# A two-batch encoder layer on eight cores: an earlier q weight load, two q tiles ahead of the left tile's transposes, and several smaller moves of work and waits

## The chip, the cores and the metric

The kernel runs on the 8 NeuronCores of one Trainium2 chip. The time is the device time in microseconds of the slowest core, from the start of the program to its end. Each core computes 128 of the 1024 output tokens (two sequences of 512), and the cores never talk to each other: neighbouring tokens that a core needs are read and recomputed by it. So the time is that of whichever core comes last.

## The reference, cut to what matters

```python
def encoder_layer(x, ...):
    h = x @ w_in
    q, k, v, f = jnp.split(h, [Q_COLS, Q_COLS + KV_COLS, Q_COLS + 2 * KV_COLS], axis=-1)
    attn = windowed_gqa(q, k, v, rel_table, sink)       # |q-k| <= 128, 8 heads, 2 kv heads
    four = fourier_mix(f, w_f)                          # Re(DFT2) per group of 128, then a map per group
    mix = jnp.concatenate([rms_norm(attn, g_attn), rms_norm(four, g_four)], axis=-1) @ w_o
    x = layer_norm(ALPHA * x + mix, ln1_g, ln1_b)
    x = layer_norm(ALPHA * x + conv_ffn(x, w_up, conv_w, conv_b, w_down), ln2_g, ln2_b)
    return x

def encode(x, ln_in_g, ln_in_b, ...):
    x = layer_norm(x, ln_in_g, ln_in_b)                 # then the one encoder_layer
```

The width is 1024, the inner width of the feed-forward part 2816. Both inputs are (1, 512, 1024) in float32.

## The kernel before, in words

Every engine has its own program, written out by hand in `build` (SyncE, GpSimd, TensorE, VectorE, ScalarE), and the programs meet in semaphores: `wait_ge` ahead of an instruction, `then_inc` behind one. Nothing reorders them, so what stands behind a waiting instruction on its engine waits too. SyncE issues all large loads on one queue, in the order in which they are written (L251 to L265): token tiles of x (`load_x`), q weights in four parts (`load_q`), k and v weights in four parts (`load_kv`), the rest.

**First stage (0 to 37 us).** A core loads its own 128 tokens (tile 1), its left neighbours (tile 0), its right ones (tile 2) and the far ones (tile 3), and four single rows, `x_ends`. For a tile, VectorE takes the statistics (`tile_stats`, L747), GpSimd the reciprocal root (`scale_of`, L327), and VectorE (L760) and ScalarE (L1099) normalise half of it each. TensorE transposes it (`window`, L437), and VectorE (L766) and ScalarE (L1105) bring the result from PSUM to `xnT` with gain and shift (`window_out`). `q_part(k)` (L444) multiplies the k-th 128 rows of the q weights with the own tokens: 4 matmuls, each shown as two instructions. k and v are computed in split precision: `xn_high` (L1119, ScalarE) rounds a tile of `xnT` to float32r, `xn_low` (L796, VectorE) takes the rest, the same is done for the weights (`kv_high` L1124, `kv_low` L801), and TensorE sums high by high, high by low (`with_high`, L463, L464) and low by high (`with_low`, L469). GpSimd adds up pairs of token tiles for the transform over positions (`add_pair`, L334, a tensor of 1024 columns). Where TensorE would be idle, `keep_warm` (L417) multiplies a constant: `WARM_OWN` times behind the own tile's transposes.

**Second stage (37 to 62 us).** Logits, softmax, the transform over positions (L504), then `through_four` (L548, L549, L552): the projection to the Fourier groups with weights that ScalarE and VectorE split into `wf_hi` (L1163) and `wf_lo` (L834) meanwhile, between the copies `z_high` and `z_low` of the transform's result. `rows_turned` (L534) transposes the two halo rows of the softmax. GpSimd adds up `xn_sum` (L366), which is read only at L627.

**Third stage (62 to 95 us).** Both parts are normalised with `w_o` centred by VectorE (L949). `project(m, part)` (L643) is the output projection, in two halves: part 0 for the attention half, part 1 for the Fourier half. The Fourier half's result is taken out of PSUM by VectorE (`mixT`, L966), squared by ScalarE (L1229), summed by GpSimd (`part_squares`, L382) and TensorE (`token_sums`, L599), and comes back as a row of scales (`token_rows`, L607) with which VectorE multiplies the half (L938). `project(m, 1)` waits for that.

**Fourth stage (95 us to the end).** 22 steps of up-projection (L713), convolution, gate, and down-projection (L723 to L725), then the last normalisation, split by columns: VectorE does the first 832 and ScalarE with GpSimd the last 192 (`OUT_COLS`, `ACT_COLS`).

The lines that set the order of the first stage on TensorE are few:

```python
            window(0)
            keep_warm(WARM_OWN, 1)
            window(1)
            pe.wait_ge(xnT_ends, 3)
            for k in range(3):
                q_part(k)
            window(2)
            for k in range(3, KT):
                q_part(k)
```

`window(i)` is of tile `TILE_ORDER[i]`: own, left, right. Its second half waits for ScalarE's normalised half.

Of the kernel before, what the change touches and what calls it, by code (L numbers as in the profile page):

```python
# [51 lines left out]
WARM_ENDS, WARM_START, WARM_OWN, WARM_SUMS = 17, 2, 8, 3  # L52
# [8 lines left out]
OUT_COLS = ((0, 512), (512, 832))  # L61
ACT_COLS = slice(832, D)
# [10 lines left out]
def build(nc, x, ends, early, setup, dft, bias, halo_row, w_q, w_kv, w_four, w_o, w_up, w_dn, ln2, y):  # L73
# [116 lines left out]
    with ExitStack() as ctx:  # L190
        ps = ctx.enter_context(nc.psum_tensor("ps", [P, 8, 512], F32))

        def sem(name):
# [12 lines left out]
        const_set, stats_done, var_ready, rstd_ready, nmr_ready, x_norm_act, x_norm_dve, ends_ps, xT_ps, xnT_act, xnT_dve, xnT_ends, xn_hi_out, xn_lo_out, wkv_hi_out, wkv_lo_out, pair_sum, pair_diff = [sem(n) for n in (  # L206
            "const_set", "stats_done", "var_ready", "rstd_ready", "nmr_ready", "x_norm_act", "x_norm_dve", "ends_ps", "xT_ps", "xnT_act", "xnT_dve", "xnT_ends",
            "xn_hi_out", "xn_lo_out", "wkv_hi_out", "wkv_lo_out", "pair_sum", "pair_diff")]
# [29 lines left out]
        def _(sp):  # L238
# [12 lines left out]
            load_x(0)  # L251
            load_x(2)
            for i in range(4):
                load_q(i)
# [59 lines left out]
        def _(pool):  # L314
# [47 lines left out]
            pool.wait_ge(xnT_ends, 3)  # L362
            for k in range(1, KT):
                if k > 1:
                    pool.wait_ge(xn_sums, k - 1)
                pool.tensor_tensor(xn_sum[:], xnT[:, 0, HALO:HALO + T] if k == 1 else xn_sum[:], xnT[:, k, HALO:HALO + T], ALU.add).then_inc(xn_sums, 1)  # L366
# [46 lines left out]
        def _(pe):  # L413
# [36 lines left out]
            keep_warm(WARM_OWN, 1)  # L450
            window(1)
            pe.wait_ge(xnT_ends, 3)
            for k in range(3):
                q_part(k)
            window(2)
            for k in range(3, KT):
                q_part(k)
# [79 lines left out]
            for h in range(FIRST_HEADS):  # L537
                weights_turned(h)
            pe.wait_ge(z_lo_out, KT - 1)
            rows_turned()  # L540
# [97 lines left out]
            def project(m, part):  # L638
                bank, col = WO_PLACES[m]
                for k in range(4 * part, 4 * part + 4):  # L640
                    if m == 0:
                        pe.wait_ge(wo_centred, k + 1)
                    last = pe.matmul(ps[:, bank, col:col + T], wo[:, k, m * P:(m + 1) * P], mixT[:, k, :], start=k == 0 and col == 0,  # L643
                                     stop=k == KT - 1, skip_group_check=True)
                return last
# [12 lines left out]
            project(3, 0)  # L658
            pe.wait_ge(tok_var_ready, 1)
            pe.wait_ge(part_sums, 2 * (GRP - 1))  # L660
            token_sums(sq_sum[:], ones[:, 0:1], True, True).then_inc(ss_ps, 1)
            project(4, 0)
            project(5, 0)
            token_rows(1)
            for m in range(6, KT):
                project(m, 0)
# [13 lines left out]
            keep_warm(WARM_SUMS, 2)  # L680
            pe.wait_ge(b_up_out, 1)
# [60 lines left out]
        def _(dve):  # L742
# [33 lines left out]
            window_out(0, *WINDOW_PARTS[0])  # L776
# [5 lines left out]
            dve.tensor_tensor(xnT[:, :, KEYS:WIN], ends_of[:, :, 2:4], by_tile(V_LNIN_B, 2), ALU.add).then_inc(xnT_ends, 1)  # L782
            dve.wait_ge(halo_in, 16)
# [9 lines left out]

            def xn_low(k):
                dve.wait_ge(xn_hi_out, k + 1)
                dve.tensor_tensor(xn_lo[:, k, :], xnT[:, k, :], xn_hi[:, k, :].bitcast(F32), ALU.subtract).then_inc(xn_lo_out, 1)  # L796
# [5 lines left out]

            for k in range(KT):
# [160 lines left out]
            for g in range(FG):  # L964
                dve.wait_ge(four_ps, g + 1)
                dve.tensor_scalar(mixT[:, GRP + g, :], ps[:, 4 + g, 256:256 + T], vec(V_GMIX, GRP + g), None, ALU.mult).then_inc(four_gain, 1)  # L966
# [124 lines left out]
        def _(act):  # L1091
# [35 lines left out]
            for k in range(3):  # L1127
                xn_high(k)
# [98 lines left out]
            for g in range(FG):  # L1227
                act.wait_ge(four_gain, g + 1)
                act.activation(sq[:, GRP + g, :], ps[:, 4 + g, 256:256 + T], ACT.Square).then_inc(four_sq, 1)  # L1229

# [168 lines left out]
```

## Time and profile before

| | us |
|---|---|
| median of 2 runs | 225.99 (225.98 to 226.01) |
| the profiled execution's own time | 226.95 |
| its slowest core's span (core 3) | 224.8 |
| spans of the 8 cores | 223.8, 222.2, 223.9, 224.8, 223.7, 223.4, 223.3, 223.3 |
| busy on the slowest core: TensorE, VectorE, ScalarE, GpSimd | 214.2, 127.6, 103.2, 37.4 |

The profiled execution was 0.96 us longer than the median, and its time is 2.1 us more than its slowest core's span. TensorE is busy for 95% of the span, but the first 45 us are a chain through all engines, and the cores differ there: the spans lie 2.6 us apart.

### The profile page before, as it was taken

What the parts mean: (1) busy time and instruction counts of PE and PEld (TensorE: products, weight loads), DVE (VectorE), ACT (ScalarE), POOL (GpSimd) and SP (SyncE); (2) the same over time, 40 slices, a digit from 0 to 9 for tenths busy, and PEclk for the clock granted to TensorE, in tenths of its full rate; (3) what the DMA queues carried; (4) which work ended last, traced back from release to release, by engine and by line L of the source; (5) the groups of instructions that cost most, each with busy time, mean ns of one, the idle gap of its engine ahead of it and who ended that gap; (6) DMA issues with size and microseconds to landing.
All of it is one profiled execution on the core that took longest, in us unless ns stands there. A gap on an engine that the chain in (4) does not pass through costs nothing.

```text
span 224.8 us, 3913 instructions; the slowest of 8 cores (222.2 to 224.8 us)
## 1 busy us (share of the span) xinstructions
PE 214.2 (95%) x1476; PEld 200.5 (89%) x1476; DVE 127.6 (57%) x325; ACT 103.2 (46%) x240; POOL 37.4 (17%) x68
## 2 busy tenths in 40 slices
PE   8888999999999999999999999999999999999980
PEld 8787768989799999999999999999999999999960
DVE  3874955894069382594555555554444444445754
ACT  2476839844893315171334444444444443344410
POOL 3332099930210813100000000000000000000003
PEclk9999999988888888888888888888888888889997
DMA  5999990981699999999667877786678317000002
GB/s 178 241 296 371 355 302 32 373 309 64 195 280 318 346 344 342 332 303 338 238 239 263 278 284 246 254 287 262 260 261 311 111 30 251 3 0 0 4 0 93
DMA packets 9851, 50.56 MB, mean 225 GB/s; under 512 B 1236, under 2 KB 1508, under 8 KB 6760
## 3 DMA queue, kind: packets, MB, share of 16 engines
q1 hardware_dynamic: 9504, 50.14, 65.9%
q8 instruction: 12, 0.20, 0.4%
q10 hardware_dynamic: 328, 0.16, 0.3%
q14 instruction: 7, 0.06, 0.1%
HBM read 49.77 MB, written 0.52 MB: 224 GB/s over the span
## 4 chain that ended last, share of the span: by engine, by line
PE 83%; DMA 8%; DVE 3%; ACT 2%; SPq 2%; issue 1%; POOL 1%; POOLq 0%; DVEq 0%
PE ps L713 39%; PE ps L643 8%; DMA wkv<-in_w_kv 8%; PE ps L723 5%; PE ps L725 5%; PE ps L724 5%; PE ps L548 2%; PE ps L552 2%; PE ps L692 2%; PE ps L549 2%; PE ps L504 2%; PE ps L586 2%; PE ps L487 2%; PE ps L469 1%; SPq L244 1%
## 5 line engine op out<-in xcount | busy, mean ns | idle before, releaser
L713 PEld LDWEIGHTS ps<-x1T,wup 128*128 128x128 f32 x672 | 91.6, 218 | 1.7
L713 PE MATMUL ps<-x1T,wup 128*128 128x130 f32 x672 | 91.8, 303 | 0.0
L1237 ACT ACTIVATE wdn_hi<-wdn 128x1024 fp32r<-128x1024 f32 x22 | 23.1, 1055 | 53.2 <-PE ps L725 53.2
L1047 DVE TENSOR_TENSOR gated_lo<-gated,gated_hi 128x128 fp32r<-128x128 f32 x22 | 6.4, 292 | 50.9 <-ACT gated_hi L1270 50.9
L913 DVE TENSOR_TENSOR wdn_lo<-wdn,wdn_hi 128x1024 fp32r<-128x1024 f32 x22 | 26.8, 1219 | 0.0
L403 POOL TENSOR_TENSOR rstd<-ve,half_neg 128x1 f32<-128x1 f32 x1 | 0.6, 552 | 128.3 <-DVE ve L1068 128.3
L723 PE MATMUL ps<-wdn_hi,gated_hi 128*128 128x512 f32 x44 | 20.7, 470 | 0.0
L725 PE MATMUL ps<-wdn_hi,gated_lo 128*128 128x512 f32 x44 | 18.7, 424 | 0.0
L724 PE MATMUL ps<-wdn_lo,gated_hi 128*128 128x512 f32 x44 | 18.7, 424 | 0.0
L643 PE MATMUL ps<-mixT,wo 128*128 128x130 f32 x128 | 18.4, 310 | 0.0
L643 PEld LDWEIGHTS ps<-mixT,wo 128*128 128x128 f32 x128 | 17.6, 223 | 0.0
L1259 ACT ACTIVATE conved<-ps,par 128x128 f32<-128x128 f32 x42 | 16.7, 444 | 1.7 <-PE ps L713 1.7
L1029 DVE SCALAR_TENSOR_TENSOR conved<-ps,par,conved 128x128 f32<-128x128 f32 x42 | 14.5, 351 | 2.9 <-ACT conved L1259 1.9
L1264 ACT ACTIVATE conved<-conved 128x128 f32<-128x128 f32 x22 | 6.8, 310 | 14.6 <-DVE conved L1034 14.6
L1034 DVE SCALAR_TENSOR_TENSOR conved<-ps,par,conved 128x128 f32<-128x128 f32 x42 | 12.6, 342 | 0.0
L725 PEld LDWEIGHTS ps<-wdn_hi,gated_lo 128*128 128x128 f32 x44 | 9.3, 211 | 2.0
L723 PEld LDWEIGHTS ps<-wdn_hi,gated_hi 128*128 128x128 f32 x44 | 9.4, 213 | 1.3 <-issue 0.2
L724 PEld LDWEIGHTS ps<-wdn_lo,gated_hi 128*128 128x128 f32 x44 | 9.3, 212 | 1.0
L417 PE MATMUL ps<-mean_w 128*128 128x128 f32 x60 | 9.1, 315 | 1.0 <-POOL half_neg L316 1.0
L548 PE MATMUL ps<-ZT_hi,wf_hi 128*128 128x260 f32 x32 | 10.1, 320 | 0.0
L549 PE MATMUL ps<-ZT_lo,wf_hi 128*128 128x260 f32 x32 | 9.5, 303 | 0.0
L417 PEld LDWEIGHTS ps<-mean_w 128*128 128x128 f32 x60 | 8.6, 228 | 1.1 <-POOL half_neg L316 1.0
(172 smaller groups left out, 324.1 us busy)
## 6 DMA issues: line engine op xcount, KB each, us to landing
wup<-in_w_up SPq DMA_DIRECT2D x22, 1024.0 KB, 8.4
wdn<-in_w_dn SPq DMA_DIRECT2D x22, 512.0 KB, 5.9
wo<-in_w_o SPq DMA_DIRECT2D x1, 4096.0 KB, 15.4
xt<-in_x SPq DMA_DIRECT2D x4, 512.0 KB, 7.0
wq<-in_w_q SPq DMA_DIRECT2D x4, 512.0 KB, 12.1
wfour<-in_w_four SPq DMA_DIRECT2D x1, 2048.0 KB, 24.6
bias<-in_bias SPq DMA_DIRECT2D x2, 768.0 KB, 18.1
wkv<-in_w_kv SPq DMA_DIRECT2D x4, 256.0 KB, 16.6
```

What stands on the lines that cost most here:

```text
L417: pe.matmul(ps[:, bank, 0:P], mean_w[:], mean_w[:], start=True, stop=True)
L548: pe.matmul(out, wf_hi[:, k, cols], ZT_hi[:, k, :], start=k == 0, stop=False)
L549: pe.matmul(out, wf_hi[:, k, cols], ZT_lo[:, k, :], start=False, stop=False)
L643: last = pe.matmul(ps[:, bank, col:col + T], wo[:, k, m * P:(m + 1) * P], mixT[:, k, :], start=k == 0 and col == 0, stop=k == KT - 1, skip ...
L713: last = pe.matmul(ps[:, UP_BANKS[f % 3][part], 0:T], wup[s][:, k, part * P:(part + 1) * P], x1T[:, k, :], start=k == 0, stop=k == KT - 1)
L723: pe.matmul(out, gated_hi[:, f % 4, :], wdn_hi[h][:, cols], start=False, stop=False, skip_group_check=True)
L724: pe.matmul(out, gated_hi[:, f % 4, :], wdn_lo[s][:, cols], start=False, stop=False, skip_group_check=True)
L725: last = pe.matmul(out, gated_lo[:, f % 4, :], wdn_hi[h][:, cols], start=False, stop=f == FT - 1, skip_group_check=True)
L913: dve.tensor_tensor(wdn_lo[s][:], wdn[s][:], wdn_hi[f % HI_SLOTS][:].bitcast(F32), ALU.subtract).then_inc(w_lo, 1)
L1029: dve.scalar_tensor_tensor(out=conved[:, f % 3, part, :], in0=src[:, 0:P], scalar=taps[:, f, part, 0:1], in1=conved[:, f % 3, part, :], op ...
L1237: act.activation(wdn_hi[f % HI_SLOTS][:], wdn[s][:], ACT.Copy).then_inc(w_hi, 1)
L1259: act.activation(conved[:, f % 3, part, :], up_out(f, part)[:, 1:1 + P], ACT.Identity, bias=taps[:, f, part, 3:4], scale=taps[:, f, part, ...
```

## The change

The q weights' first part is loaded ahead of the right tile. TensorE does `q_part(0)` and `q_part(1)` behind the own tile's transposes and 3 instead of 8 constant multiplications, then the left tile's transposes, `q_part(2)` and `(3)`, the right tile's transposes and the other four. VectorE writes the four single rows into `xnT` ahead of the own tile instead of behind it, and rounds the tiles 0 and 1 of `xnT` to float32r itself. GpSimd starts `xn_sum` only when VectorE has written all of `wf_lo`. `rows_turned` waits for five of the low copies instead of seven. In the third stage ScalarE squares the Fourier half straight from PSUM and then scales it out of PSUM itself, `project(4, 0)` moves ahead of the token sums, `project(6, 0)` ahead of the token rows, and the multiplications that write over the Fourier results wait for them to be read. In the wait for the first layer norm's sums, one of three constant multiplications gives way to four short float32r ones. VectorE takes 32 more columns of the last step.

```diff
-WARM_ENDS, WARM_START, WARM_OWN, WARM_SUMS = 17, 2, 8, 3
+WARM_ENDS, WARM_START, WARM_OWN, WARM_SUMS, WARM_SHORT = 17, 2, 3, 2, 4
-OUT_COLS = ((0, 512), (512, 832))
-ACT_COLS = slice(832, D)
+OUT_COLS = ((0, 512), (512, 864))
+ACT_COLS = slice(864, D)
...
             load_x(1)
             load_x(0)
+            load_q(0)
             load_x(2)
-            for i in range(4):
+            for i in range(1, 4):
                 load_q(i)
...
             pool.wait_ge(xnT_ends, 3)
+            pool.wait_ge(wf_lo_out, KT)
             for k in range(1, KT):
...
             window(0)
             keep_warm(WARM_OWN, 1)
+            pe.wait_ge(xnT_ends, 3)
+            q_part(0)
+            q_part(1)
             window(1)
-            pe.wait_ge(xnT_ends, 3)
-            for k in range(3):
-                q_part(k)
+            q_part(2)
+            q_part(3)
             window(2)
-            for k in range(3, KT):
+            for k in range(4, KT):
                 q_part(k)
...
+            pe.wait_ge(z_lo_out, 5)
+            rows_turned()
             pe.wait_ge(z_lo_out, KT - 1)
-            rows_turned()
...
                 bank, col = WO_PLACES[m]
+                if part == 0 and m >= 4:
+                    pe.wait_ge(four_gain, m - 3)
...
             project(3, 0)
+            project(4, 0)
             pe.wait_ge(tok_var_ready, 1)
             pe.wait_ge(part_sums, 2 * (GRP - 1))
             token_sums(sq_sum[:], ones[:, 0:1], True, True).then_inc(ss_ps, 1)
-            project(4, 0)
             project(5, 0)
+            project(6, 0)
             token_rows(1)
-            for m in range(6, KT):
-                project(m, 0)
+            project(7, 0)
...
             keep_warm(WARM_SUMS, 2)
+            pe.wait_ge(w_hi, 1)
+            for i in range(WARM_SHORT):
+                pe.matmul(ps[:, 2, 0:T], wdn_hi[0][:, i * P:(i + 1) * P], wdn_hi[0][:, 512:512 + T], start=True, stop=True)
...
             dve.wait_ge(early_in, 16)
-            window_out(0, *WINDOW_PARTS[0])
             dve.wait_ge(ends_ps, 1)
             ...
             dve.tensor_tensor(xnT[:, :, KEYS:WIN], ends_of[:, :, 2:4], by_tile(V_LNIN_B, 2), ALU.add).then_inc(xnT_ends, 1)
+            window_out(0, *WINDOW_PARTS[0])
...
+            def xn_first_high(k):
+                dve.tensor_scalar(xn_hi[:, k, :], xnT[:, k, :], 1.0, None, ALU.mult).then_inc(xn_hi_dve, 1)
+
             def xn_low(k):
-                dve.wait_ge(xn_hi_out, k + 1)
+                if k < 2:
+                    dve.wait_ge(xn_hi_dve, k + 1)
+                else:
+                    dve.wait_ge(xn_hi_out, k - 1)
...
+            dve.wait_ge(xnT_ends, 3)
+            dve.wait_ge(xnT_dve, 3 * HALF_K)
+            for k in range(2):
+                xn_first_high(k)
             for k in range(KT):
                 xn_low(k)
...
-            for g in range(FG):
-                dve.wait_ge(four_ps, g + 1)
-                dve.tensor_scalar(mixT[:, GRP + g, :], ps[:, 4 + g, 256:256 + T], vec(V_GMIX, GRP + g), None, ALU.mult).then_inc(four_gain, 1)
             part_var(1)
...
             act.wait_ge(xnT_ends, 3)
-            for k in range(3):
-                xn_high(k)
+            xn_high(2)
             kv_high(0)
...
             for g in range(FG):
-                act.wait_ge(four_gain, g + 1)
+                act.wait_ge(four_ps, g + 1)
                 act.activation(sq[:, GRP + g, :], ps[:, 4 + g, 256:256 + T], ACT.Square).then_inc(four_sq, 1)
+            for g in range(FG):
+                act.activation(mixT[:, GRP + g, :], ps[:, 4 + g, 256:256 + T], ACT.Copy, scale=vec(V_GMIX, GRP + g)).then_inc(four_gain, 1)
```

## Rows read from the trace of the kernel before

**Rows 1.** Spans and mean granted TensorE clock of three cores.

```profile
core 2: 223.9 us, clock 0.860
core 3: 224.8 us, clock 0.862
core 5: 223.4 us, clock 0.855
```

**Rows 2.** Chain of waits, core 3 (start us, us, what).

```profile
4.71 16.94 DMA wkv<-in_w_kv
```

**Rows 3.** TensorE timeline, core 2: start us, us, engine, line, operation.

```profile
10.17 1.95 PE L417 MATMUL ps<-mean_w 128*128 128x128 f32 x16
12.98 1.09 PE L437 MATMUL ps<-eye,xt 128*128 128x128 f32 x8 [0.86 <-ACT xt L1099]
17.47 4.65 PE L444 MATMUL ps<-xnT,wq 128*128 128x130 f32 x40
24.83 1.69 PE L469 MATMUL ps<-xn_hi,wkv_lo 128*128 128x386 f32 x8
```

**Rows 4.** VectorE timeline, core 2.

```profile
10.59 1.37 DVE L766 TENSOR_SCALAR xnT<-ps,cst 128x128 f32<-128x128 f32 x4
15.53 0.54 DVE L760 TENSOR_SCALAR xt<-xt,mv,rstd 128x512 f32<-128x512 f32 x1
23.14 1.03 DVE L796 TENSOR_TENSOR xn_lo<-xnT,xn_hi 128x386 fp32r<-128x386 f32 x2 [0.26 <-ACT xn_hi L1119]
```

**Rows 5.** GpSimd timeline, core 2.

```profile
14.43 0.55 POOL L327 TENSOR_TENSOR rstd<-ve,half_neg 128x1 f32<-128x1 f32 x1 [2.78 <-DVE ve L751]
16.49 2.42 POOL L334 TENSOR_TENSOR xsum<-xt 128x1024 f32<-128x1024 f32 x1 [1.15 <-ACT xt L1099]
27.09 0.93 POOL L327 TENSOR_TENSOR rstd<-ve,half_neg 128x1 f32<-128x1 f32 x1 [8.18 <-DVE ve L751]
```

**Rows 6.** Core 5: issue of q's first part, its landing, VectorE and TensorE timelines.

```profile
L244 SPq DMA_DIRECT2D wq<-in_w_q x1: 430/430/430, 2.2 to 2.2; - x1
DMA to landing us min/median/max: 10.9/10.9/10.9
11.72 1.26 DVE L747 BATCH_NORM_STATS2 bn<-xt 128x6 f32<-128x512 f32 x2
24.16 1.68 PE L469 MATMUL ps<-xn_hi,wkv_lo 128*128 128x386 f32 x8
```

**Rows 7.** Core 2, second stage: timelines of VectorE, ScalarE, GpSimd, TensorE.

```profile
41.11 0.96 DVE L834 TENSOR_TENSOR wf_lo<-wfour,wf_hi 128x512 fp32r<-128x512 f32 x1
43.76 0.67 DVE L834 TENSOR_TENSOR wf_lo<-wfour,wf_hi 128x512 fp32r<-128x512 f32 x1
46.14 0.22 ACT L1173 ACTIVATE ZT_hi<-z_ends 128x8 fp32r<-128x8 f32 x1 [1.53 <-DVE z_ends L865]
41.04 4.66 POOL L366 TENSOR_TENSOR xn_sum<-xn_sum,xnT 128x130 f32<-128x130 f32 x6
45.21 0.42 PE L548 MATMUL ps<-ZT_hi,wf_hi 128*128 128x260 f32 x1
49.11 0.30 PE L548 MATMUL ps<-ZT_hi,wf_hi 128*128 128x260 f32 x1
50.31 0.30 PE L548 MATMUL ps<-ZT_hi,wf_hi 128*128 128x260 f32 x1
```

**Rows 8.** Core 2, third stage: timeline of TensorE.

```profile
70.94 2.31 PE L643 MATMUL ps<-mixT,wo 128*128 128x130 f32 x16
73.32 0.41 PE L599 MATMUL ps<-ones,sq_sum 128*65 128x1 f32 x4
```

**Rows 9.** Core 2, the end: timeline of GpSimd.

```profile
220.62 0.59 POOL L410 TENSOR_TENSOR acc<-acc,bias 128x192 f32<-128x192 f32 x1
```

**Rows 10.** Constant multiplications at the start, core 3: ns min/median/max, starts.

```profile
L417 PE MATMUL ps<-mean_w x7: 421/421/421, 1.6 to 2.9; 128*128 128x128 f32 x7
```

**Rows 11.** Core 3 by stretch: last three columns granted clock, DMA share, GB/s.

```profile
60.00:100.00 40.00, 39.93 (x307) 39.74 (x306) 24.77 (x63) 19.95 (x50) 9.90 (x22) 0.81 1.00 322
```

More of the change, by code:

```diff
@@ L204, in build @@
         dn_in = [sem(f"dn_in{s}") for s in range(DN_SLOTS)]
-        const_set, stats_done, var_ready, rstd_ready, nmr_ready, x_norm_act, x_norm_dve, ends_ps, xT_ps, xnT_act, xnT_dve, xnT_ends, xn_hi_out, xn_lo_out, wkv_hi_out, wkv_lo_out, pair_sum, pair_diff = [sem(n) for n in (
+        const_set, stats_done, var_ready, rstd_ready, nmr_ready, x_norm_act, x_norm_dve, ends_ps, xT_ps, xnT_act, xnT_dve, xnT_ends, xn_hi_dve, xn_hi_out, xn_lo_out, wkv_hi_out, wkv_lo_out, pair_sum, pair_diff = [sem(n) for n in (
             "const_set", "stats_done", "var_ready", "rstd_ready", "nmr_ready", "x_norm_act", "x_norm_dve", "ends_ps", "xT_ps", "xnT_act", "xnT_dve", "xnT_ends",
-            "xn_hi_out", "xn_lo_out", "wkv_hi_out", "wkv_lo_out", "pair_sum", "pair_diff")]
+            "xn_hi_dve", "xn_hi_out", "xn_lo_out", "wkv_hi_out", "wkv_lo_out", "pair_sum", "pair_diff")]
         k_ps, q_ps, v_ps, k_out, q_out, qh_out, v_zero, vT_out, v_rows, v_out, nsink_set, s_ps, logit_done, sink_col, ex_done, den_ready, p_ready = [sem(n) for n in (
```

## The prediction

> **What bounds the kernel now.** I read the spans of the cores first, then the chain of waits, then the timelines of the first 100 us, core by core, and the landings of the first loads. The time is 2.1 us more than the slowest span (226.95 against 224.8, core 3 [rows 1]). The unprofiled median, 225.99, answers to a span of 223.9, and that is what core 2 and nearly core 0 have. So I take core 3 of the profiled execution as a worse case than usual and make the sum on cores 2 and 5.
>
> From about 50 us on TensorE is always occupied, at a granted clock of 0.81 of 2.4 GHz [rows 11]; only removed stalls help there. Before, the cores differ. On core 3 the chain goes through the first k weights, 16.94 us from issue to landing, at 21.65 [rows 2]. On core 2 it goes through the own and left tiles: TensorE does 16 constant instructions from 10.17, idles 0.86 us, transposes the left tile from 12.98 and is then never short of work; the last five q tiles start at 17.47, the low-by-high products of k at 24.83 [rows 3]. VectorE's low copies of x end at 24.17, one step ahead of that [rows 4], so two engines nearly bind together. Core 5 started earlier, but its q weights landed only at 13.1 (issued 2.2, 10.9 to landing); its low-by-high products start at 24.16 [rows 6].
>
> **First stage, core 2.** Removing ten constant instructions takes 1.2 us off TensorE (1.95 for 16 [rows 3]). A q tile costs 0.93 at most (4.65 for five [rows 3]). The four single rows now go ahead of the own tile on VectorE. They take about 0.4 us, my estimate from nearly equal small instructions of the same timeline, so the first q tile can start at 10.59 + 0.4 + 0.34 = 11.35 [rows 4] if its weights are there. They take the right tile's place; on core 2 I expect them at 10.3 to 11.3. Two q tiles end at 13.2, the left tile's transposes (0.93) at 14.1 instead of 13.9. Two more q tiles end at 15.95. The right tile's statistics are no obstacle here: that tile lands about where q's first part did, 12.2, and VectorE comes to it at 12.6 anyway. VectorE's half is normalised at 16.07 [rows 4], the transposes end at 17.0, four q tiles at 20.6, against 21.9 before: 1.3 us earlier on TensorE.
>
> VectorE gets less. It is free for its two new rounding copies at about 18.0, but GpSimd's sum of two token tiles runs from 16.49 for 2.42 us [rows 5]. Do the two run together? GpSimd's small power took 0.55 at 14.43 and 0.93 at 27.09, when it began just behind an SBUF-to-SBUF subtraction of VectorE [rows 5]; and the first weight subtraction took 0.96 with GpSimd's sums beside it, 0.67 later [rows 7]. So I let the copies wait until 18.9. A copy of 386 columns costs 0.3 (bounds 0.2 and the 0.5 of a low copy, 1.03 for two [rows 4]). Two copies and eight low copies then end at 18.9 + 0.6 + 3.9 = 23.4 against 24.17. The weights' low parts follow, and k's low-by-high products start 0.8 us earlier, not 1.3. ScalarE gives two copies away and stays ahead.
>
> **First stage, core 5.** Here the right tile can't land before q's first part did, 13.1, where VectorE was ready for it at 11.72 [rows 6]. That is 1.4 us late. Statistics, the left tile's copies and the normalisation follow: 13.1 + 1.6 + 1.25 + 0.55 = 16.5, transposes to 17.4, q to 21.0 (21.2 before), and the sum on GpSimd lasts to 19.3. VectorE's low copies end at 23.8, 0.3 later than before; k's products start about 0.2 later. Core 5 was 0.5 us ahead of core 2 [rows 1] and becomes the slowest of the ordinary cores: 223.4 + 0.2 against 223.9 - 0.8. **The first stage is worth 0.4 us on the slowest core**, between -0.2 (all cores like core 5) and 1.3 (all like TensorE on core 2).
>
> **Second stage.** GpSimd's seven sums leave the time of the weight subtractions and run behind them; at 0.47 to 0.97 each they end 4 to 5 us later, still 5 us ahead of their reader. VectorE's first two subtractions fall from 0.96 to 0.67, 0.6 us in all [rows 7]. ScalarE, which idled 1.53 us for VectorE at 46.14 and so brought its last three weight copies late, is served that much sooner. TensorE needs 3.90 us for the 24 products from 45.21 to 49.11, but at the spacing of the next ones (1.20 for nine) they take 3.2: a stall of 0.7 [rows 7]. 0.6 of it goes, and the halo transposes move into a wait, 0.1 more. At a clock of 0.81 that is 0.7 of stall but only 0.55 us at the end, since the clock rises again near 202 to 204 us on all cores and what is saved is then run fast. Bounds: 0 and 0.8.
>
> **Third stage.** The token sums start 2.38 us behind 16 instructions that need 2.14 [rows 8]; with the squares no longer behind VectorE's centring and one more product ahead, this wait goes. It is 0.24 at most; I take 0.07, because the turn from one kind of product to the other has some of it anyway. The scales come 0.7 to 0.8 us later, but TensorE has one more product (1.07) in between. I cost the removal on VectorE at nothing; its eight weight sums then end 0.7 later and delay the first residual sum by as much, which the 0.3 and 0.6 us gaps behind it absorb. The constant multiplications of this stage fill the same wait as before: nothing.
>
> **The end.** GpSimd's two steps on 192 columns take 0.59 each [rows 9], on 130 columns elsewhere 0.41: 32 fewer columns save 0.08 each, or 0.15 in all. VectorE's two extra steps cost 0.07, and its store leaves 0.9 us earlier than ScalarE's.
>
> **The sum:** 225.99 - 0.4 - 0.55 - 0.07 - 0.15 = **224.8 us**. Against the profiled execution's own 226.95 it would be 226.2, if a core waits for its k weights to 21.65 again: the first term is then 0.
>
> **Rivals.**
> 1. *Late k weights decide in ordinary runs too* (17%). Core 3 shows the mechanism, the 225.99 against 226.95 speaks against it. The first stage gives 0: 225.2 us.
> 2. *VectorE's copies run beside GpSimd's sum* (18%). No row shows a one-source copy meeting a long GpSimd instruction. The copies then end 0.9 us sooner, core 2 gains the full 1.3, core 5 gains 0.3 since its q tiles end at 21.0, and the stage is worth 0.8: 224.4 us. The Trainium skill ("SBUF — State Buffer", section "SBUF: two separate sides") says that the two engines share a port pair whose holder keeps it for the whole instruction. By that rule this rival falls; the trace agrees for two-source instructions (0.93 against 0.55).
> 3. *GpSimd's sums weren't what slowed VectorE* (13%). The 0.96 of the first two subtractions would stay, ScalarE's copies come as late, and the second stage gives 0: 225.4 us. Against it: the later ones take 0.67 though the sums still run; but those began behind VectorE's.
> 4. *TensorE falls to its lower clock* (4%), the slower side. With 3 instead of 8 constant products it may idle ahead of the first q tile. At the start each constant instruction took 0.22 (seven from 1.6 to 2.9 [rows 10]) against 0.12 warm. Four q tiles and two tiles' transposes are 48 instructions, so 4.8 us if all run so; I take half, 2.4, against 1.3 gained: k's products start 1.1 later, the other stages still gain 0.77: 226.3 us. It decides if the q weights land more than about a microsecond behind TensorE's readiness; the 0.86 us idle of core 2 did not do it [rows 3]. The skill ("TensorE: Matmul & The Clock Gate", "What's actually happening") has the low clock as the state without activity.
> 5. *The change does less than it says* (3%): a new wait (the right tile, the port) cancels all of it, 226.0 us.
>
> **How the numbers follow.** My case has 45%, and 224.8 is its time. The range takes in rivals 1 to 3 with their bounds: the low end 223.7 is all gains at full (1.3, 0.8, 0.07, 0.15), the high end 225.9 is a first stage at -0.2 with nothing from the second, less a little. No case comes near 2% (4.5 us), which is about what this measurement can tell from no change: faster 0.01, same 0.98, slower 0.01.
>
> **What would show it.** The first q tiles start by 11.4 on core 2, behind six constant instructions. L747's third pair starts at the landing of the right tile, over a microsecond later on cores like 5. VectorE's first rounding copy begins, or ends, with GpSimd's sum. All eight L834 take 0.67, L548's stall is under 0.2. L599 follows L643 without a gap. The last GpSimd steps take 0.5. It would be wrong if q's first part doesn't land by 11.4 when third in the queue, or if a later first part of k appears on several cores.

## The result, and the profile after the change

The kernel takes **225.10 us** (median of 41 runs, 224.28 to 230.15) against 226.01 us (40 runs of before): ratio 0.9962, 95% interval 0.9951 to 0.9972, or 0.9 us less (0.6 to 1.1). The forecast was 224.8 with a range of 223.7 to 225.9. The profiled execution took 224.66 us. In the experiments below, runs whose cores were granted a lower clock than those of their companions are left out, which leaves e11 two runs of 13.

The spans of its cores and their mean granted TensorE clock:

```profile
core 0: 200.2 us, clock 0.992
core 2: 221.8 us, clock 0.858
core 4: 222.3 us, clock 0.859
core 5: 222.0 us, clock 0.855
```

Cores 0, 1, 6 and 7 were granted the full clock in this execution and don't set the time; cores 2 to 5 compare with [rows 1]. So the comparison is made there, from one event to the next and not from zero: the left tile's normalisation starts at another moment on each core and in each execution (10.35 to 12.13 us before, 10.28 to 11.75 after). ScalarE does it alone for the left tile, all 1024 columns; on core 2 before and after:

```profile
11.68 1.24 ACT L1099 ACTIVATE xt<-xt,nmr,rstd 128x1024 f32<-128x1024 f32 x1 [2.06 <-POOL nmr L329]
11.18 1.24 ACT L1116 ACTIVATE xt<-xt,nmr,rstd 128x1024 f32<-128x1024 f32 x1 [1.77 <-POOL nmr L330]
```

**First stage.** TensorE, core 2 of the kernel after (start us, us, engine, line, operation), answering to [rows 3]:

```profile
9.95 0.83 PE L419 MATMUL ps<-mean_w 128*128 128x128 f32 x6
11.02 2.03 PE L446 MATMUL ps<-xnT,wq 128*128 128x130 f32 x16 [0.23 <-DVE xnT L776]
12.88 1.04 PE L439 MATMUL ps<-eye,xt 128*128 128x128 f32 x8
13.93 2.06 PE L446 MATMUL ps<-xnT,wq 128*128 128x130 f32 x16
16.70 3.75 PE L446 MATMUL ps<-xnT,wq 128*128 128x130 f32 x32
23.57 1.69 PE L473 MATMUL ps<-xn_hi,wkv_lo 128*128 128x386 f32 x8
```

VectorE and GpSimd there, answering to [rows 4, 5]:

```profile
10.47 1.36 DVE L776 TENSOR_SCALAR xnT<-ps,cst 128x128 f32<-128x128 f32 x4
17.93 1.21 DVE L805 TENSOR_SCALAR xn_hi<-xnT 128x386 fp32r<-128x386 f32 x2
19.07 3.85 DVE L812 TENSOR_TENSOR xn_lo<-xnT,xn_hi 128x386 fp32r<-128x386 f32 x8
16.24 2.41 POOL L335 TENSOR_TENSOR xsum<-xt 128x1024 f32<-128x1024 f32 x1 [1.42 <-ACT xt L1116]
```

Two q tiles now run where the constants and the 0.86 us idle were. The new copies start at 17.93 and end at 19.14; GpSimd's sum ends at 18.65, 0.49 us before them. The low copies end at 22.92 and k's low-by-high products start at 23.57: 12.39 us behind the left tile's normalisation at 11.18, where it was 13.15 (24.83 less 11.68). Core 5, the right tile's statistics and the same copies, answering to [rows 6]:

```profile
12.47 1.29 DVE L757 BATCH_NORM_STATS2 bn<-xt 128x6 f32<-128x512 f32 x2 [0.78 <-DMA xt<-in_x]
18.13 0.90 DVE L805 TENSOR_SCALAR xn_hi<-xnT 128x386 fp32r<-128x386 f32 x2
23.45 1.68 PE L473 MATMUL ps<-xn_hi,wkv_lo 128*128 128x386 f32 x8
```

**Second stage**, core 2, answering to [rows 7]: VectorE's first subtraction, ScalarE's wait, GpSimd's sums behind them, TensorE's products 1 and 25:

```profile
39.68 0.69 DVE L854 TENSOR_TENSOR wf_lo<-wfour,wf_hi 128x512 fp32r<-128x512 f32 x1
44.16 0.22 ACT L1189 ACTIVATE ZT_hi<-z_ends 128x8 fp32r<-128x8 f32 x1 [0.97 <-DVE z_ends L885]
47.48 3.04 POOL L368 TENSOR_TENSOR xn_sum<-xn_sum,xnT 128x130 f32<-128x130 f32 x6
43.84 0.42 PE L553 MATMUL ps<-ZT_hi,wf_hi 128*128 128x260 f32 x1
47.16 0.30 PE L553 MATMUL ps<-ZT_hi,wf_hi 128*128 128x260 f32 x1
```

0.69 instead of 0.96, 0.97 instead of 1.53, and 3.32 us for the 24 products instead of 3.90 (3.32 to 3.58 on cores 2 to 5, where it was 3.89 to 3.91). GpSimd's six sums take 3.04 instead of 4.66 once they run behind VectorE's subtractions. **Third stage and end**, core 2, answering to [rows 8, 9]: the token sums follow the products without a gap, and the last step is shorter.

```profile
68.99 3.37 PE L650 MATMUL ps<-mixT,wo 128*128 128x130 f32 x24
72.19 0.38 PE L604 MATMUL ps<-ones,sq_sum 128*65 128x1 f32 x4
218.59 0.52 POOL L412 TENSOR_TENSOR acc<-acc,bias 128x160 f32<-128x160 f32 x1
```

The stretches between the events, read from the timelines. The two left columns are cores 2 to 5 of the two profiles of the result. The two right ones are the means of eight cores of e9 and e7 below: the same two kernels at the full granted clock. The first up-projection is the first one on normalised rows (L713 before, L723 after); the last down-projection is taken at its end, all other events at their start.

```
us from .. to                             before        after         before e9      change e7
left normalisation .. k low by high       13.15,15.41,  12.39,12.89,  13.29          12.98
                                          13.15,13.53   12.41,12.79   13.14..14.26   12.41..14.20
k low by high .. last Fourier product     40.10         39.42         38.06          37.35
.. first up-projection                    28.82         28.75         25.57          25.08
.. last down-projection                   123.37        123.46        107.15         107.15
.. end of the span                        6.69          6.66          6.61           6.57
```

### The profile page after: what moved, and what is told of

Read it like the earlier page. It is cut to its first block, busy times and chain, and to the rows that moved or that the text cites. A ratio compares the mean times of both kernels' runs of the same rounds, so it can differ in the third digit from the quotient of the medians.

```text
span 222.0 us, 3900 instructions; the slowest of 8 cores (198.7 to 222.3 us)
## 1 busy us (share of the span) xinstructions
PE 212.9 (96%) x1468; PEld 200.5 (90%) x1468; DVE 126.6 (57%) x323; ACT 103.6 (47%) x242; POOL 36.0 (16%) x68
## 4 chain that ended last, share of the span: by engine, by line
PE 89%; DMA 5%; DVE 3%; POOL 1%; SPq 1%; issue 0%; POOLq 0%; ACT 0%; DVEq 0%
PE ps L723 40%; PE ps L650 8%; PE ps L733 5%; PE ps L734 5%; PE ps L735 5%; DMA xt<-in_x 5%; PE ps L508 3%; PE ps L553 2%; PE ps L557 2%; PE ps L702 2%; PE ps L554 2%; PE ps L446 2%; PE ps L491 2%; PE ps L591 2%; PE ps L473 1%; PE ps L531 1%
## 5 line engine op out<-in xcount | busy, mean ns | idle before, releaser
L723 PEld LDWEIGHTS ps<-x1T,wup 128*128 128x128 f32 x672 | 91.7, 218 | 1.7
L723 PE MATMUL ps<-x1T,wup 128*128 128x130 f32 x672 | 91.9, 303 | 0.0
L419 PE MATMUL ps<-mean_w 128*128 128x128 f32 x48 | 8.5, 345 | 1.0 <-POOL half_neg L317 1.0
L557 PE MATMUL ps<-ZT_hi,wf_lo 128*128 128x260 f32 x32 | 8.9, 306 | 0.0
## 6 DMA issues: line engine op xcount, KB each, us to landing
bias<-in_bias SPq DMA_DIRECT2D x2, 768.0 KB, 15.5
```

The lines of the kernel that those rows point to most:

```text
L557: return pe.matmul(out, wf_lo[:, k, cols], ZT_hi[:, k, :], start=False, stop=k == KT - 1)
L723: last = pe.matmul(ps[:, UP_BANKS[f % 3][part], 0:T], wup[s][:, k, part * P:(part + 1) * P], x1T[:, k, :], start=k == 0, stop=k == KT - 1)
```

## The experiments

Twelve kernels ran, in three groups of four; the kernels of a group shared one chip and its runs of before. The granted clock differed between the chips, and the time of before with it: 219.57 us on the first chip (mean clock 0.89), 204.80 and 204.92 on the others (0.99). The ratio of times has an interval of some 0.3%, as large as a part of this change. The mean of the eight spans, taken run by run, is finer: given below as the difference to before on the same chip, with twice its standard error. Differences between chips have more behind them than this error.

### Each part alone (first chip)

**e1**: the q weights' early load, TensorE's new order, VectorE's single rows first and its two copies. **e2**: GpSimd's wait and the move of `rows_turned`. **e3**: the third stage and the 32 columns.

In short, not as code:

```
 e1:  load_q(0) ahead of load_x(2), q_part(0) and (1) ahead of window(1), WARM_OWN 3, xn_first_high
 e2:  pool.wait_ge(wf_lo_out, KT), rows_turned() behind z_lo_out 5 instead of 7
 e3:  ACT squares and scales from PSUM, project(4, 0) and (6, 0) earlier, WARM_SUMS 2 and four short ones, OUT_COLS to 864
```

> The kernel before with the first stage's part of the change alone: q's first part loaded third, two q tiles ahead of the left tile, three constant products, the single rows first, two rounding copies by VectorE. My theory: from the end of the left tile's normalisation on, k's low-by-high products start 0.75 us sooner (13.15 to 12.4 us on core 2 of the two traces), so the time falls by 0.5 to 0.7 us. Rival, the clock takes it back: the granted clock falls to 0.81 earlier by as much as the work is ahead, and the time falls by less than 0.3. Rival, the late tile: the first stage is worth nothing on the slowest core, 0.0.

> The kernel before with the two waits of the second stage alone: GpSimd's seven sums behind VectorE's low copies of the Fourier weights, the halo transposes after five instead of seven low copies. My theory: all eight weight subtractions take 0.68 us, the 24 products of the first Fourier group fit in 3.2 to 3.4 us instead of 3.90, and the time falls by 0.4 to 0.6. Rival, the sums weren't the cause: two subtractions stay at 0.96 and the time stays within 0.1.

> The kernel before with the third stage's part and the 32 moved columns alone. My theory: the token sums follow the products without a gap (0.1 to 0.2 us), GpSimd's last two steps take 0.52 instead of 0.59 each: the time falls by 0.15 to 0.35. Rival: the later scales or the later weight sums open a new wait on TensorE, and the time stays or rises by up to 0.3.

Measured, as ratio of times: e1 0.9980 (0.9952 to 1.0008), e2 0.9995 (0.9965 to 1.0026), e3 0.9977 (0.9954 to 1.0001). None is told from no change by its time. The mean spans: e1 -0.74 (0.19), e2 -0.04 (0.28), e3 -0.29 (0.19). The first stage holds the largest part on this chip, and the second gave next to nothing, where 0.4 to 0.6 was expected: without it the 24 Fourier products took 3.15 to 3.69 us on the eight cores (e3), with it 2.99 to 3.34, so there was less to win than the 3.90 of [rows 7]. VectorE and GpSimd on core 2 of e3, where GpSimd does not wait:

```profile
41.90 0.68 DVE L839 TENSOR_TENSOR wf_lo<-wfour,wf_hi 128x512 fp32r<-128x512 f32 x1
40.97 4.96 POOL L366 TENSOR_TENSOR xn_sum<-xn_sum,xnT 128x130 f32<-128x130 f32 x6
```

The sums run beside the subtractions, but here even the first subtraction takes 0.68 us, not 0.96, and the sums take 4.96, not 4.66. It is so on all 16 cores of e1 and e3: the first subtraction begins 0.92 or 0.93 us behind the six sums, where in [rows 7] it begins 0.07 behind them. What e2 was to remove wasn't there on this chip, as far as these two kernels show, whose second stage is as before. Whether VectorE or GpSimd waits changes with the moment at which they meet; what moved that moment was not tested. TensorE's granted clock from 24 to 26 us, 0.81 here and 1.00 in the trace of [rows 7], is one candidate.

### VectorE's two copies taken away: e4 (first chip)

The whole change, but ScalarE makes all eight high copies.

```diff
-            for k in range(2):
-                xn_first_high(k)
...
-            xn_high(2)
+            for k in range(3):
+                xn_high(k)
```

> The changed kernel with all eight rounding copies of x on ScalarE, as before; everything else changed. Theory A, the chain of copies binds the first stage and TensorE's order only makes room: ScalarE reaches its last copy 0.8 us later, k's low-by-high products start 0.6 to 0.8 us later, the time is 0.5 to 0.8 above the changed kernel's. Theory B, as in my prediction's rival: VectorE's two copies lose their gain to the wait for GpSimd's sum, and without them the time is within 0.2 of the changed kernel's.

Ratio 0.9994 (0.9965 to 1.0023), mean span -0.66 (0.32) against the -1.07 of the three parts together. That is a sum (the change itself did not run on this chip), and the difference of 0.4 has an error of 0.5, so the spans can't choose between the two theories; the trace can. ScalarE and VectorE, core 2 of e4:

```profile
18.34 1.36 ACT L1126 ACTIVATE xn_hi<-xnT 128x386 fp32r<-128x386 f32 x3
...
18.91 1.50 DVE L806 TENSOR_TENSOR xn_lo<-xnT,xn_hi 128x386 fp32r<-128x386 f32 x3 [1.02 <-ACT xn_hi L1126]
20.84 1.50 DVE L806 TENSOR_TENSOR xn_lo<-xnT,xn_hi 128x386 fp32r<-128x386 f32 x3 [0.43 <-ACT xn_hi L1126]
22.61 1.03 DVE L806 TENSOR_TENSOR xn_lo<-xnT,xn_hi 128x386 fp32r<-128x386 f32 x2 [0.27 <-ACT xn_hi L1126]
```

VectorE waits 0.43 and 0.27 us for copies between its low ones, and from k's first product to the low-by-high ones it takes 3.85 us on every core, against 3.09 to 3.43 on seven of the eight of e1 on the same chip. TensorE's head start of about 1.15 us (k's first product 9.03 us behind the left normalisation on core 2, instead of 10.20) is there with either engine: 9.06 and 9.05 on the two cores of e4 whose loads came in time; the copies on VectorE keep some 0.5 us more of it. That is theory A with a smaller size than its 0.6 to 0.8.

### GpSimd's sum in two halves: e5, and the change again: e7 (second chip)

```diff
-            add_pair(0)
+            add_pair(0, 0, 512)
+            add_pair(0, 512)
```

> The kernel after the change, but GpSimd's sum of the own side's token tiles is made in two instructions: columns 0 to 511 as soon as VectorE has normalised them (about 15.6 us, 0.6 us before ScalarE's half), then the rest. Theory (VectorE's two rounding copies stand still while GpSimd's sum runs): the sum ends 0.5 to 0.6 us earlier, the copies end 0.3 to 0.5 us behind it as before, k's low-by-high products start 0.3 to 0.5 us earlier after the left tile's normalisation (12.4 to 12.0 on cores like core 2), and the mean of the eight spans is 0.2 to 0.4 us below that of the change itself. Rival (the copies take 0.6 us each by themselves): they still take 1.2 us and end where they did. Other rival (TensorE or ScalarE sets k's start by now): copies end earlier, k's low-by-high products don't.

> The change itself, for comparison on this chip. By the parts measured alone as the mean of the eight spans (first stage -0.74, second -0.04, third and end -0.29, each within 0.14 us) it is 1.07 us below the kernel before if they add up, and about 0.8 if the early start of the second stage, which brings TensorE's clock down earlier, or a lost overlap takes some back. By the sum of the prediction it would be 1.17.

e7: 203.36 us, ratio 0.9924 (0.9897 to 0.9951), mean span -1.63 (0.12), more than any of the three expected figures. The stretches in the table above say where: 0.31 in the first stage, 0.71 in the second, 0.49 in the third and 0.04 at the end, 1.55 in all. The second and the third are what the parts alone on the first chip had not shown. e5: 203.62 us, 0.9942 (0.9922 to 0.9961), -1.72 (0.10). Core 5 of e7, GpSimd and VectorE:

```profile
16.50 2.42 POOL L335 TENSOR_TENSOR xsum<-xt 128x1024 f32<-128x1024 f32 x1 [1.43 <-ACT xt L1116]
18.02 1.39 DVE L805 TENSOR_SCALAR xn_hi<-xnT 128x386 fp32r<-128x386 f32 x2
```

Core 0 of e5, the same two:

```profile
15.23 2.56 POOL L335 TENSOR_TENSOR xsum<-xt 128x512 f32<-128x512 f32 x2 [0.88 <-DVE xt L771]
17.30 0.98 DVE L806 TENSOR_SCALAR xn_hi<-xnT 128x386 fp32r<-128x386 f32 x2
```

In e7 the sum ends at 18.92 and the copies at 19.41, in e5 at 17.79 and 18.28: the copies end 0.49 us behind the sum both times, with 1.39 and 0.98 us on record. On all 16 cores of e5 and e7 it is 0.48 to 0.50, though their record runs from 0.72 to 1.39. A cost of their own would fix their length; here their end is fixed. The two take at most 0.49 us, and what stands ahead of it is waiting. **They don't run beside GpSimd's sum.** The time of k's low-by-high products fell as the theory said (12.07 against 12.41 us on cores whose loads came in time, 12.64 against 12.98 as the mean of eight), but the mean span over all runs only by 0.09 (0.13), and the time not at all. So e5 is no better kernel that can be told from the change.

### The old order of the loads: e6 (second chip)

```diff
-            load_q(0)
             load_x(2)
-            for i in range(1, 4):
+            for i in range(4):
```

> The kernel after the change, with the loads in the old order (right tile ahead of the q weights). Theory (the load is what makes the two early q tiles possible): q's first part lands at 12 to 13, TensorE idles 1 to 1.7 us ahead of the first q tile, k's products start about 1 us later than in the change, the low-by-high ones 0.3 to 0.6 us later, since VectorE gets the right tile sooner; the mean span is 0.2 to 0.5 us above the change. Rival (the order of the loads is free, since VectorE sets k's low-by-high products): mean span within 0.1 us of the change. Rival on the other side (the late right tile costs more than the q weights give): 0.2 us below it.

Ratio 1.0011 (0.9976 to 1.0046): the whole gain in time is gone; the mean span is 1.01 (0.19) above e7, twice the upper end of what was expected. TensorE, core 2 of e6:

```profile
9.73 0.83 PE L418 MATMUL ps<-mean_w 128*128 128x128 f32 x6
13.52 2.03 PE L445 MATMUL ps<-xnT,wq 128*128 128x130 f32 x16 [2.95 <-DMA wq<-in_w_q]
```

and ScalarE there:

```profile
16.46 1.50 ACT L1121 ACTIVATE xnT<-ps,cst 128x127 f32<-128x127 f32 x4 [2.96 <-PE ps L438]
```

The wait of 0.6 to 2.95 us for the q weights holds up more than q: the left tile's transposes stand behind the two q tiles, and VectorE's and ScalarE's copies of that tile behind them. The expectation (0.2 to 0.5) had counted on VectorE getting the right tile sooner; it did, and could not go on with it. Over the eight cores TensorE waits 1.68 us on average ahead of its first q tile, in e7 0.61, and k's low-by-high products start 14.10 us behind the left tile's normalisation instead of 12.98: the added wait arrives whole (core 7 of e6, with a lowered clock, is in these means; see rival 4).

### GpSimd's sums beside VectorE again: e8 (second chip)

```diff
-            pool.wait_ge(wf_lo_out, KT)
```

> The kernel after the change without GpSimd's wait for VectorE's eight low parts of the Fourier weights, so its seven sums run beside them again. Theory (GpSimd's sums slow VectorE's first subtractions): the first one or two take 0.96 us again instead of 0.68, the 24 products of the first Fourier half take 0.2 to 0.6 us longer, and the mean span is 0.1 to 0.4 us above the change. Rival (this part is worth nothing, as its run alone, -0.04, suggests): the subtractions are slow but the mean span stays within 0.1 us, because what TensorE loses there it would have waited for later.

Ratio 0.9957 (0.9932 to 0.9981), mean span 0.73 (0.14) above e7, where 0.1 to 0.4 was expected. VectorE and GpSimd, core 0 of e8:

```profile
40.70 0.96 DVE L853 TENSOR_TENSOR wf_lo<-wfour,wf_hi 128x512 fp32r<-128x512 f32 x1
42.06 0.96 DVE L853 TENSOR_TENSOR wf_lo<-wfour,wf_hi 128x512 fp32r<-128x512 f32 x1
43.35 0.67 DVE L853 TENSOR_TENSOR wf_lo<-wfour,wf_hi 128x512 fp32r<-128x512 f32 x1
...
40.62 4.67 POOL L367 TENSOR_TENSOR xn_sum<-xn_sum,xnT 128x130 f32<-128x130 f32 x6
```

Taking the wait away brings the 0.96 back, twice, on all eight cores, and the stall: from k's low-by-high products to the last Fourier product it is 38.08 us, as in the kernel before (38.06), against 37.35 in e7. The move of `rows_turned` gives nothing without the wait. Its run alone (e2) had said the part is worth nothing. On that chip the subtractions were not slowed without it; here they are, and the part is nearly half of all.

### The kernel before, a second time: e9 (third chip)

> The kernel before, for a second trace. Theory (the k weights that landed late on one core were an accident of one execution): no core, or one of the eight at most, has its first part of k later than 20 us; on the others k's low-by-high products start 13.15 to 13.5 us after the left tile's normalisation, as in the first trace. Rival (late k weights decide in ordinary runs): two or more cores show it, and the slowest span is one of theirs.

Ratio 0.9994 (0.9970 to 1.0019), mean span +0.02 (0.13), as it should be. One core of eight had its first k weights late. ScalarE, core 1 of e9:

```profile
20.27 0.63 ACT L1124 ACTIVATE wkv_hi<-wkv 128x512 fp32r<-128x512 f32 x1 [0.72 <-DMA wkv<-in_w_kv]
```

Its low-by-high products start at 14.26 us, those of the other seven at 13.14 or 13.15. Its span, 202.4, is 0.5 below the slowest. In e7 one core of eight had the same (ScalarE idle 1.18 us until 19.77, 14.20 us), also not the slowest; in the first trace of before it was the slowest [rows 1, 2]. For the kernel before the theory stands: one core of eight in each of two traces. For the kernel after it is too simple. ScalarE is ready for the k weights about 1 us sooner there, and meets their landing more often: it waits for the first part on three cores of the result's trace (0.24 to 0.59 us), three of e7 (0.15 to 1.18) and four of e10 (0.39 to 1.51), and on none to two in the other kernels with the new order.

### No constants ahead of the q tiles: e10 (third chip)

```diff
-WARM_ENDS, WARM_START, WARM_OWN, WARM_SUMS, WARM_SHORT = 17, 2, 3, 2, 4
+WARM_ENDS, WARM_START, WARM_OWN, WARM_SUMS, WARM_SHORT = 17, 2, 0, 2, 4
```

> The kernel after the change with none instead of 3 constant multiplications behind the own tile's transposes. Theory (they only fill a wait for VectorE or for the q weights): TensorE idles 0.9 to 1.1 us ahead of the first q tile, the mean of the eight spans stays within 0.1 us of the change, the granted clock stays up and a matmul there takes what it took. Rival (TensorE falls to its lower clock without them): the first q tiles take up to twice their time, k's products start 1 to 2 us later, the mean span is over 0.5 us longer.

Ratio 0.9960 (0.9933 to 0.9987), mean span -1.40 (0.15), so 0.23 (0.19) above the change as the second chip had it; that is more than the 0.1 expected, but across two chips. In the traces the stretch up to k's low-by-high products is 13.26 us on average against 12.98 in e7, and the difference lies where loads came late; on the three cores without that (0, 2 and 7) it is 12.37 to 12.41, as in the change. ScalarE on core 1 of e10, whose span is the longest of the eight (201.2) and whose stretch is 14.61 us:

```profile
20.58 0.63 ACT L1141 ACTIVATE wkv_hi<-wkv 128x512 fp32r<-128x512 f32 x1 [1.51 <-DMA wkv<-in_w_kv]
```

So late k weights, with a late q part (TensorE waits 1.36 us for it there), do make the slowest core of that execution. TensorE idles 0.91 to 1.53 us ahead of the first q tile, the two q tiles take 2.03 us as in the change, and no stretch from 8 to 30 us has a granted clock below 0.97. The rival falls for idles of this length.

### The right tile later still: e11 (third chip)

```diff
             load_q(0)
+            load_q(1)
             load_x(2)
-            for i in range(1, 4):
+            for i in range(2, 4):
```

> The kernel after the change with the second part of the q weights ahead of the right tile too, so that tile lands 1 to 1.5 us later (13 to 14 us instead of 11.6 to 12.6). It prices a late right tile. The prediction's reckoning for core 5 (a tile that lands 1.4 us after VectorE is ready for it costs 1 us at k's low-by-high products): the right tile's normalisation, GpSimd's sum and the copies come 0.8 to 1.4 us later, and the mean of the eight spans is 0.6 to 1.2 us above the change. Rival (there is slack, because TensorE's q tiles fill the time): under 0.3 us.

Ratio 0.9996 (0.9948 to 1.0044). From two runs the mean span is -0.43, some 1.2 above the change. VectorE, core 5 of e11, waits for the tile:

```profile
13.88 1.29 DVE L758 BATCH_NORM_STATS2 bn<-xt 128x6 f32<-128x512 f32 x2 [2.20 <-DMA xt<-in_x]
19.54 0.90 DVE L806 TENSOR_SCALAR xn_hi<-xnT 128x386 fp32r<-128x386 f32 x2
```

The statistics come 1.41 us later than on core 5 of the change (12.47), the copies too (18.13), and k's low-by-high products 14.26 us behind the left tile's normalisation instead of 12.79: nothing in between absorbs it. Against a core with all loads in time (12.39), a wait of 0.78 us for the tile costs 0.40 and one of 2.20 costs 1.87: some 0.35 of it is free, as in the prediction's reckoning (1.4 late costs 1.0), which holds.

### The third stage and the end undone: e12 (third chip)

> The kernel after the change with the third stage and the end as before (VectorE scales the Fourier half, old order of the output projection, 832 columns for VectorE, three long constant multiplications). By the prediction's terms (0.07 and 0.15) the mean of the eight spans is 0.22 us above the change; by the run of these parts alone (-0.29, within 0.1) 0.3. If the expected 0.22 are all at the end, the stretch from the Fourier products to the first up-projection is unchanged within 0.1 us.

Ratio 0.9962 (0.9940 to 0.9984), mean span -1.02 (0.13), so 0.61 (0.18) above the change. TensorE, core 0 of e12:

```profile
66.10 1.95 PE L648 MATMUL ps<-mixT,wo 128*128 128x130 f32 x16
68.97 0.37 PE L604 MATMUL ps<-ones,sq_sum 128*65 128x1 f32 x4 [0.92 <-POOL sq_sum L384]
80.98 0.83 PE L419 MATMUL ps<-mean_w 128*128 128x128 f32 x6
81.65 0.34 PE L604 MATMUL ps<-mean_w,sq_sum 128*65 128x1 f32 x4
```

and of e7:

```profile
66.69 2.85 PE L650 MATMUL ps<-mixT,wo 128*128 128x130 f32 x24
69.37 0.34 PE L604 MATMUL ps<-ones,sq_sum 128*65 128x1 f32 x4
80.65 0.61 PE L419 MATMUL ps<-mean_w 128*128 128x128 f32 x4
81.76 0.37 PE L604 MATMUL ps<-mean_w,sq_sum 128*65 128x1 f32 x4
```

At the full clock the wait for the squares is 0.92 us, not 0.24 [rows 8]: TensorE gets there sooner, the other engines don't. 0.44 of it comes back at once: the constants before the layer norm's sums now fill 1.11 us (80.65 to 81.76) instead of 0.67. 0.49 is left between the Fourier products and the first up-projection (25.57 to 25.08, on every core). By GpSimd's last step the last store can go 4.30 us behind the start of the last matmul instead of 4.46; together 0.65, against 0.61 by the spans. The profiled spans don't show that second part: from the end of the last matmul they take 6.52 us on average in e12 and 6.57 in e7. The expectation, no change ahead of the end, is refuted for this clock and holds at 0.81 (28.82 to 28.75).

## Why the prediction was right, and where it was off

**The time.** Forecast 224.8, measured 225.1. The sum was -1.17, measured -0.91 (0.63 to 1.11), so the sum lies just outside the interval of the difference. Part of the closeness is luck: counted from the left tile's normalisation, the spans of cores 2, 4 and 5 fell by 1.60, 1.60 and 1.43 us, more than the sum, and some of that did not reach the time.

**First stage, core 2: right.** -0.8 was forecast between the left tile's normalisation and k's low-by-high products; -0.76 measured. The order of limits was right too: TensorE 1.15 ahead, VectorE and its copies giving back the rest. The copies cost 0.49 for two, where 0.6 was taken, and GpSimd's sum ended 0.24 later behind the left tile's normalisation than before (7.47 against 7.23), where the prediction had left it in place; these and smaller errors cancel.

**First stage, core 5: mis-sized.** A loss of 0.2 was forecast, a gain of 0.74 measured (13.53 to 12.79). The failed term is "here the right tile can't land before q's first part did, 13.1": it landed at 12.5, its statistics began at 12.47, not 13.1, the sum ended at 18.53, not 19.3, and the copies at 19.03, not 19.9. A landing time of the old queue was taken for the new one, though the place in the queue and the requests ahead of it had changed. The mechanism stands: e11 put the tile 1.4 us later and the copies came 1.4 us later.

**What the slowest core gains.** The prediction's own figures for the slowest ordinary core, from 223.9 to 223.6, give 0.3; it took 0.4. Cores 2, 4 and 5 gained 0.7 each. But the stretch, once 13.14 or 13.15 on 12 of the 16 cores traced, now runs from 12.39 to 14.2 with the landing of q's first part, the right tile and k's. The prediction had named two signs of being wrong, and both appear in part. q's first part did not land by 11.4 on one core of eight: TensorE waits for it to 12.36 us on core 6 of the result's trace and to 12.40 on core 7 of e7 (stretches of 13.96 and 13.71). And ScalarE waits for the first part of k on several cores (see e9). Neither takes the gain away, but both make it uneven. And the time exceeds the slowest span by more: 2.08 to 2.12 us on all three chips for the kernel before (each 0.05 wide), 2.35 (0.08) as the mean of 44 runs of the kernel after in the result, 2.3 to 2.5 in e5 to e8 and 2.2 to 2.3 in e1, e4, e10 and e12, which all have the early load or the new order; e2 and e3, which have neither, show 2.0 and 2.1 (e11, with two runs, 2.1). So 0.1 to 0.4 us of what the spans gain doesn't reach the time. It goes with the first-stage part; by what way is open.

**Second stage: right** for the kernel and clock it was read from. 0.7 of stall forecast, 0.68 measured on cores 2 to 5, 0.71 at full clock, and e8 shows the wait as the cause. Not all of it is in the 24 products: the forecast remainder of under 0.2 is there on cores 2 to 4 (3.32 to 3.39 against 3.2), on core 5 it is 0.38. That only 0.55 would arrive, because the clock rises again near 202 us whatever was saved, fits the 0.09 us more from the first up- to the last down-projection at 0.81, and nothing at full clock; but that stretch scatters by 0.3 us over the eight cores of before, so it is not shown.

**Third stage: right at the clock of the trace** (0.07 forecast, 0.07 measured), and seven times as much at the full clock. **The end:** 0.15 forecast, 0.16 in the chain to the last store; the spans show 0.03 to 0.04, within the scatter of 6.4 to 6.9 us of that stretch.

**The rivals.**

- 1, late k weights: the ordinary time of before does not hang on them (e9). After the change they are met more often, though by little on cores 2 to 5 of the result's trace (0.29 us, on core 3).
- 2, copies beside GpSimd's sum: refuted, the copies' end hangs on the sum's. The Trainium skill ("SBUF — State Buffer", section "SBUF: two separate sides") has GpSimd's instructions and those of VectorE with two SBUF inputs or in a two-port performance mode exclude each other on a shared port pair: whichever starts first holds it for the whole instruction. A copy has one source, so the rule reaches it only through that mode, a condition that the prediction left out and no trace shows; that the copies wait, the traces do show, 0.49 us behind the sum on 16 cores.
- 3, the sums not the cause: refuted by e8; on the first chip, though, the 0.96 was not there even with the sums beside (e1, e3).
- 5, a new wait that cancels all: refuted.
- 4, the low clock: not in the first 40 us of the traces of the change or of before, but in three experiments (e4, e6 and e11).

TensorE, core 7 of e6:

```profile
12.12 3.46 PE L445 MATMUL ps<-xnT,wq 128*128 128x130 f32 x16 [2.05 <-DMA wq<-in_w_q]
```

and that core's stretch (busy us by engine, then granted clock, DMA share, GB/s):

```profile
13.00:14.00 1.00, 1.00 (x6) 1.00 (x6) 0.01 (x1) 0.00 (x0) 0.81 (x2) 0.50 1.07 274
```

The granted clock was 0.50, the level of 1.2 GHz, from about 12.5 to 15.5 us, and the two q tiles took 3.46 instead of 2.03. The forecast's point, "more than about a microsecond behind TensorE's readiness", is too simple: 2.95 us on core 2 of e6 did not do it, 2.05 on core 7 did. The price for two tiles, 1.4 us for 16 instructions, fits the 2.4 taken for half of 48.

## What to carry to other kernels

Whoever moves a load in a queue should not keep the old landing time for it, and should count everything that stands behind the waiting instruction in order: in e6 the added stall reached the end of the stage whole, and cost 1.0 us where 0.2 to 0.5 had been expected. A wait that lets one engine's background work run later can be worth more than a shorter chain, if two engines exclude each other. And a part that gives nothing when run alone (e2) can be worth 0.7 us elsewhere: the delay it removes may be missing where it was tried. A trace of a kernel without the part shows that (0.68 instead of 0.96 in e3), and its time does not.

## What the runs showed of the hardware that was not expected

The same kernel was granted full clock throughout on some cores and chips and 0.81 on others: 200.2 us for core 0 and 221.8 for core 2 in one execution of the change. On the first chip every trace has 0.81 on all cores in the stretch from 24 to 26 us; in the result's traces it comes only between 41 and 45 us. The shorter stalls of TensorE are worth less the slower it is: in the kernel before, the wait for the squares is 0.92 us at 1.00 (core 0 of e9) and 0.24 at 0.81 [rows 8]. GpSimd's six small sums take 4.67 us beside VectorE's subtractions and 3.04 without them, so the exclusion costs both engines; where they met 0.9 us later (e1, e3), it cost GpSimd 4.96 and the subtractions nothing.
